# One decoder layer in float32: the MLP's engine orders drawn anew, its sums moved to VectorE, its activations loaded in pieces

### Which function is being tuned?

```
x = x + gt1 * mix
h = _rmsnorm(x, g2n) * (1 + sc2) + sh2
x = x + gt2 * (jnp.square(jax.nn.relu(h @ w_up)) @ w_down)   # w_up 1024 x 4096, w_down 4096 x 1024
```

### What does the change do?

1. GpSimd no longer works in the norm stage and in w_up. The 12 activation sums of the norm stage (`t3`, `t1`, `t4`), the four activation sums of each p (`x_sum`) and the four weight sums of each p (`wsum`) run on VectorE. For w_down GpSimd keeps the weight sums from stage 17 on.
2. `v1` writes to a buffer of its own, `VB`, in the place where TB4 lay; the fourth sum is written over `B21`.
3. The lists of VectorE and ScalarE in the norm stage and in w_up are drawn anew. ScalarE reads c11 out earlier, and relu and square are apart.
4. The last p of w_up does not go through DRAM: its operands are written straight into `XX` (`x_out`). The groups of w_down take the pairs in the order 0, 7, 1, 2, ... 6 (`k_group`), so that the last pair comes second, with 7 loads in place of 14.
5. TensorE waits for each of the 7 operands of a group by itself (`ring[i]`), not for all 14 loads. The loads for the next group are issued two operands in each stage, not all 14 in the first.

Buffers, and the new helpers:

```diff
-XPOS = (1, 5, 4, 3, 2, 6, 0)
+XPOS = (0, 5, 4, 3, 1, 6, 2)
...
-    B22, TB4 = RS[:, 0, :], RS[:, 1, :]
+    B22, VB = RS[:, 0, :], RS[:, 1, :]
...
+    def x_out(p, i, x):
+
+        if isinstance(p, int) and p == UP - 1:
+            return xd(1, i)[:, 1, x, :]
+        return XS[:, XPOS[i], x, :].bitcast(F32R)
...
+    def k_group(g):
+
+        if isinstance(g, int):
+            return 0 if g == 0 else UP // 2 - 1 if g == 1 else g - 1
+        return g - 1
```

SyncE, from the last p of w_up on, and in each stage of w_down; then TensorE's wait:

```diff
         p = UP - 1
+        load_xd(0, 0, 0, 7 * p + 1)
         sp.wait_ge(s["wl5"], 7 * UP)
         load_down(0, 0, 0, 0)
         load_down(1, 1, 0, 1)
+        for i in range(1, 7):
+            load_xd(0, 0, i, 7 * p + i // 2 + 1)
         store_t(p - 1)
-        for i in range(7):
-            load_xd(0, 0, i, 7 * p + i // 2 + 1)
...
-                elif d == 0 and not last:
-                    for i in range(7):
-                        load_xd(g + 1, 1 - b, i, 7 * (P0 - 1) + i + 1)
+                if not last:
+                    for i in ((0, 1), (2, 3), (4, 5), (6,))[d]:
+                        load_xd(g + 1, 1 - b, i, 7 * (UP + 4 * g) + i + 1)
...
-                    if d == 0 and i == 0:
-                        pe.wait_ge(xdi[b], 112 * (g - b) + 224)
+                    if d == 0:
+                        pe.wait_ge(ring[i], ring_count(g, i))
```

ScalarE's list in one p of w_up:

```diff
-                relu2(p - 1, 3, B12)
+                relu5(p - 1, 3, B12)
+                act.wait_ge(s["rl5"], 3 * p)
+                square5(p - 1, 4, B12)
                 s1_copy(p, UB[:])
-                thi(p - 1)
+                thi(p - 1, 0)
+                thi(p - 1, 1)
...
             w(0)
+            c11(p)
+            if not first:
+                thi(p - 1, 2)
+            act.wait_ge(s["c11c"], p + 1)
+            square5(p, 1, B11)
+            if not first:
+                thi(p - 1, 3)
+            bhi(p, 0, B11, 1)
+            w(1)
+            w(2)
+            w(3)
             act.wait_ge(s["t22c"], p + 1)
...
+            relu5(p, 1, B22)
             w(4)
             act.wait_ge(s["c21c"], p + 1)
-            relu2(p, 2, B21)
+            relu5(p, 2, B21)
+            w(5)
+            act.wait_ge(s["rl5"], 3 * p + 1)
+            square5(p, 2, B22)
+            act.wait_ge(s["rl5"], 3 * p + 2)
+            square5(p, 3, B21)
             bhi(p, 4, B21, 3)
-            w(5)
+            bhi(p, 6, B22, 2)
```

VectorE: the norm stage from the third operand on, the sums, and the list in one p of w_up:

```diff
+        t3(0)
+        xlo(4, 0)
+        for k in range(1, 4):
+            hb(k, 1)
+            hb(k + 4, 1)
+            t3(k)
             xlo(4, k)
...
+        t2(0)
         for k in range(4):
-            t2(k)
             xlo(2, k)
+            if k < 3:
+                t2(k + 1)
             xlo(1, k)
+        t1(0)
+        for k in range(4):
+            if k < 3:
+                t1(k + 1)
+            xlo(3, k)
...
+            out, a, b = ((TB1, B12, B11), (TB2, B22, B12), (TB3, B22, TB1), (B21, B21, TB3))[j]
+            dve.tensor_tensor(out, a, b, ALU.subtract).then_inc(s["tt5"], 1)
...
+                if j == 0:
+                    dve.wait_ge(w5d_in[0] if last else s["w5_in"], 16 if last else 16 * P0 + 16)
+                    dve.wait_ge(s["wl5"], 7 * P0)
...
                 t12(p - 1)
                 up_lo(p, 6)
-                blo(p - 1, 3, TB1)
-                blo(p - 1, 2, TB2)
+                x_sum(p - 1, 0)
+                x_sum(p - 1, 1)
+                x_sum(p - 1, 2)
+                tlo(p - 1, 0)
+                x_sum(p - 1, 3)
                 u2(p)
-                blo(p - 1, 1, TB3)
-                blo(p - 1, 5, TB4)
                 v1(p)
+                wsum(0)
+                t22(p)
+                tlo(p - 1, 1)
+                wsum(1)
+                tlo(p - 1, 2)
+                wsum(2)
             w(0)
+            w(1)
             if not first:
-                t22(p)
+                tlo(p - 1, 3)
+            t21(p)
+            wsum(3)
+            w(2)
+            w(3)
+            w(4)
+            blo(p, 0, B11)
+            w(5)
+            blo(p, 4, B21)
             blo(p, 6, B22)
```

More of the change, by code:

```diff
@@ L713, in _ @@
             pool.tensor_tensor(half(k, 0), half(k, 0), RSTD[:, 0:HALF], ALU.mult).then_inc(s["hbp"], 1)
[L714 to L750, removed]
+        pool.wait_ge(s["sum5"], 4 * (UP + 1))
         def down(g, last=False):
@@ L1085, in _ @@
         square(2)
-        for k in range(1, 4):
-            xhi(0, k)
+        xhi(0, 1)
         rms(2)
+        xhi(0, 2)
+        xhi(0, 3)
         for k in range(3):
@@ L1164, in _ @@
         act.wait_ge(s["c12c"], UP)
-        relu2(UP - 1, 3, B12)
+        relu5(UP - 1, 3, B12)
+        act.wait_ge(s["rl5"], 3 * UP)
+        square5(UP - 1, 4, B12)
         s1_copy(UP, UBUF[0])
-        thi(UP - 1)
+        for j in range(4):
+            thi(UP - 1, j)
         def down(g, last=False):
@@ L1221, in ada0 @@
             for n in range(4 * q, 4 * q + 4):
[L1222 removed]
+                pe.wait_ge(ring[n % RING0], 16 * (n // RING0 + 1))
                 for x in range(2):
@@ L2119, in v1, with t22 @@
             dve.wait_ge(s["pd5"], prod(p, 2))
+            if not (isinstance(p, int) and p == 0):
+                dve.wait_ge(s["t22c"], p)
+            dve.tensor_tensor(two(VB), acc(2), two(UB[:]), ALU.add).then_inc(s["v1c"], 1)
+        def t22(p):
+            dve.wait_ge(s["v1c"], p + 1)
+            dve.wait_ge(s["pd5"], prod(p, 3))
             if isinstance(p, int) and p == 0:
@@ L2123, in v1, with x_sum, tlo @@
                 dve.wait_ge(s["tt5"], 4 * (p - 1) + 3)
[L2124 to L2129 removed]
+            dve.tensor_tensor(two(B22), acc(3), two(VB), ALU.add).then_inc(s["t22c"], 1)
+        def x_sum(p, j):
+            if j == 0:
+                dve.wait_ge(s["b5"], 4 * p + 4)
+            if j == 3:
+                dve.wait_ge(s["xl5"], 7 * p + 2)
+            elif isinstance(p, int) and p == 0:
+                dve.wait_ge(s["xl2"], len(XSEQ))
+            else:
+                dve.wait_ge(s["xl5"], 7 * (p - 1) + 4 + j)
+            if j >= 2:
+                dve.wait_ge(s["tt5"], 4 * p + 2 * j - 3)
+            out, a, b = ((TB1, B12, B11), (TB2, B22, B12), (TB3, B22, TB1), (B21, B21, TB3))[j]
+            dve.tensor_tensor(out, a, b, ALU.subtract).then_inc(s["tt5"], 1)
+        def tlo(p, j):
+            blo(p, *((3, TB1), (2, TB2), (1, TB3), (5, B21))[j])
         def t21(p):
@@ L2195, in _ @@
         down_lo(UP, 0, 6)
-        blo(UP - 1, 3, TB1)
-        blo(UP - 1, 2, TB2)
-        blo(UP - 1, 1, TB3)
-        blo(UP - 1, 5, TB4)
+        for j in range(4):
+            x_sum(UP - 1, j)
+        for j in range(4):
+            tlo(UP - 1, j)
         def gate(n):
```

151 lines of the change are left out of this document (75 added, 76 removed).

### What does the profiler show before the change?

How to read it: one execution, slowest core, us unless ns; L and a number is a source line. 1 busy time by engine, 2 the same in 40 slices (tenths; PEclk the granted TensorE clock), 3 DMA queues, 4 the chain that set the end, 5 groups by cost and what they waited for, 6 DMA issues and landing times.

```text
span 1868.2 us, 31598 instructions
## 1 busy us (share of the span) xinstructions
PE 1738.0 (93%) x11702; PEld 1668.8 (89%) x11702; DVE 1021.4 (55%) x1796; ACT 661.7 (35%) x1261; POOL 385.2 (21%) x322
## 2 busy tenths in 40 slices
PE   7999999999999999999999589899899589999997
PEld 3899999999999999999999489899899589999996
DVE  3644325444454445333354886777776356666678
ACT  5443323322333223222233355555555222222223
POOL 0000000000000000000001355555554233434343
PEclk9999999999999999999999789999999789999999
DMA  8444534322233220211233125555556955556532
GB/s 299 136 140 145 182 113 126 98 70 60 74 85 96 79 62 22 79 45 45 81 105 115 35 104 208 209 209 209 209 209 242 360 209 204 217 208 223 209 138 105
DMA packets 211653, 269.29 MB, mean 144 GB/s; under 512 B 18923, under 2 KB 163223, under 8 KB 211590
## 3 DMA queue, kind: packets, MB, share of 16 engines
q1 hardware_dynamic: 204870, 259.79, 40.9%
q10 hardware_dynamic: 6720, 8.67, 1.4%
HBM read 185.74 MB, written 82.68 MB: 144 GB/s over the span
## 4 chain that ended last, share of the span: by engine, by line
PE 64%; DVE 12%; issue 9%; ACT 6%; DMA 4%; POOL 4%; SPq 1%; DVEq 0%; POOLq 0%; ACTq 0%
PE PS L1280 43%; PE PS L1497 11%; DVE WHL L2030 3%; PE PS L1208 2%; POOL RG L735 2%; ACT RG L1113 2%; DMA WR<-in_w_down 2%; PE PS L1333 1%; POOL RS L735 1%; PE PS L1224 1%; DVE RG L1566 1%; ACT RG L1103 1%; ACT RG L1105 1%; DMA XX<-xd_d 1%; DMA RG<-xm_d 1%
## 5 line engine op out<-in xcount | busy, mean ns | idle before, releaser
L1497 PE MATMUL PS<-XX,WHL 128*128 128x264 f32 x5376 | 704.2, 295 | 97.3 <-DVE RS L2124 27.7
L1497 PEld LDWEIGHTS PS<-XX,WHL 128*128 128x128 f32 x5376 | 695.2, 198 | 106.4 <-issue 51.4
L1280 PE MATMUL PS<-XH,whi 128*128 128x352 f32 x1728 | 562.5, 326 | 1.8 <-issue 1.8
L1280 PE MATMUL PS<-XH,wlo 128*128 128x352 f32 x1728 | 555.7, 322 | 0.0
L1280 PE MATMUL PS<-XL,whi 128*128 128x352 f32 x1728 | 555.0, 321 | 0.0
L1280 PEld LDWEIGHTS PS<-XH,whi 128*128 128x128 f32 x1728 | 324.8, 188 | 7.2 <-issue 5.3
L1280 PEld LDWEIGHTS PS<-XL,whi 128*128 128x128 f32 x1728 | 325.6, 188 | 0.9
L1280 PEld LDWEIGHTS PS<-XH,wlo 128*128 128x128 f32 x1728 | 325.0, 188 | 0.0
L685 POOL TENSOR_TENSOR WS_<-WR 128x256 f32<-128x256 f32 (+1 forms) x48 | 52.9, 1103 | 1086.9 <-DMA WR<-in_w_up 1012.3
L1571 DVE TENSOR_TENSOR wlo<-raw,whi 128x1024 fp32r<-128x1024 f32 x72 | 88.0, 1222 | 107.2 <-ACT whi L827 106.3
L2145 DVE TENSOR_TENSOR RG<-RG 128x528 fp32r<-128x528 f32 x80 | 83.2, 1042 | 89.9 <-ACT RG L1113 87.9
(11 more groups left out here) (325 smaller groups left out, 1824.0 us busy)
## 6 DMA issues: line engine op xcount, KB each, us to landing
xd_d<-RG SPq DMA_DIRECT2D x112, 528.0 KB, 2.7
XX<-xd_d SPq DMA_DIRECT2D x112, 528.0 KB, 9.6
raw<-in_w_in SPq DMA_DIRECT2D x64, 512.0 KB, 5.0
araw<-in_w_ada SPq DMA_DIRECT2D x48, 512.0 KB, 5.2
WR<-in_w_up SPq DMA_DIRECT2D x16, 1024.0 KB, 5.5
WR<-in_w_down SPq DMA_DIRECT2D x32, 512.0 KB, 4.3
zp_d<-zr ACTq DMA_DIRECT2D x16, 512.0 KB, 2.7
Z<-zp_d SPq DMA_DIRECT2D x8, 1024.0 KB, 5.8
```

The costliest lines, as they stand in the source:

```text
L1280: ins = pe.matmul(PB[:, bank, 0:BLK], w[:, w0:w0 + P], x[:, k, a0:a1], start=(k == 0 and j == 0), stop=(k == n_k - 1 and j == 2))
L1497: ins = pe.matmul(acc(ACC[i])[:, u, :], w[wx], x[xx], start=(i < 4 and k == 0 and j == 0), stop=(k == n_k - 1 and j == 2), skip_group_chec ...
```

### What were the times without the change?

| | us |
|---|---|
| median of 3 runs (1859.17 to 1861.34) | 1859.27 |
| the profiled execution, its own time | 1869.97 |
| its span, first to last instruction | 1868.2 |
| TensorE busy in the span | 1738.0 |
| VectorE, ScalarE, GpSimd busy | 1021.4, 661.7, 385.2 |
| mean granted TensorE clock, share of full speed | 0.964 |

### What did the forecast say?

The prediction took TensorE as the bound, with waits in the norm stage, w_up, crossing and w_down behind late sums and loads. Savings 8.5 + 37 + 0.5 + 27 + 30 = 103 took 1859.3 to 1756 us, range 1742 to 1786.

### Did it help?

The edit saved 5.4% of the run time.

The changed kernel takes 1759.24 us in the median of 4 runs (1758.67 to 1760.29), the kernel before 1860.3 (1859.17 to 1861.54): a ratio of 0.9457, 95% interval 0.9441 to 0.9474, or 101.1 us less. Forecast were 1756 us, with a range from 1742 to 1786 and a chance of 0.94 for faster.

What follows compares the result with a forecast made beforehand.

Steps and rivals of the forecast that it cites:

- Norm stage, 8.5: Norm stage: with its twelve sums on VectorE, product 0 of p = 1 starts 8.5 us earlier; bounds 5 and 12.
- w_up, 37: w_up, p = 1 to 14: without the wait for `v1` a p takes 20.6 us, saving 37 us; bound 39.
- the 1.5 us that I had added for a lower clock behind the gap before p = 1: Start of w_up: an estimated 1.5 us cost of the lower clock, added to 14 x 20.6 us.
- VectorE binds: Rival in w_up: VectorE's pace sets a p at 21.9 or 25.2 us, total 1776 or 1825 us; chance 0.1.
- the slower rival at the same place: Rival in w_up: VectorE's pace above 0.94 us eats all other savings, at 1.0 giving 1890 us; chance 0.04.
- Last p, 0.5: Last p of w_up: 20.6 us for 21.15, saving 0.5 us.
- Crossing, 27: w_up to w_down, four stages: the 17.5 us operand wait goes, 52.2 us for 79.33, saving 27; bounds 14 and 33.
- the walk: Crossing: VectorE's list followed from the start of the last p, T, with V1 of stage 16 done at T+33.1.
- 2.5 lost to the lower clock, an estimate: Crossing, stage 17: it takes 12.7 us, of which 2.5 are lost to the lower clock.
- w_down, 30: w_down, stages 20 to 43: weight tiles no longer stand behind 14 loads of `XX`, saving 30 us; bounds 22 and 30.
- The missing 30 are six waits: w_down, stages 20 to 43: the 30 us above 245.4 are six waits for weight tiles, one in each group.
- every saving is waiting, and I take it to be equal in both: Whole sum: made on the profiled execution, 1869.97 us, and taken off the median, 1859.27, all savings being waits.

Runs made afterwards that it cites:

- experiment 5: Changed kernel with the twelve half-tile sums of the norm stage (t3, t1, t4) given back to GpSimd: 1764.0 us, ratio 0.9489.
- experiment 4: Changed kernel with the weight sums of w_up, with those of p = 1 and stage 16, given back to GpSimd: 1760.97 us, ratio 0.9465.
- experiment 2: Kernel before with only VectorE's list in w_up re-ordered, `u2`, `v1` and `t22` going earlier: 1837.63 us, ratio 0.9867.
- 8: Changed kernel without the buffer `VB`, `v1` written into B22 in place again: 1761.0 us, ratio 0.9481.
- experiment 10: Changed kernel with only VectorE's list at the crossing redrawn, V1 of stage 16 made between the last activation sums: 1762.85 us, ratio 0.9479.
- 7: Changed kernel with the last p through DRAM again, natural pair order, 14 loads, stores of p = 15 ahead of the residual loads: 1769.56 us, ratio 0.9522.
- 6: Changed kernel with TensorE waiting for all seven operands at the first product of a w_down group: 1761.93 us, ratio 0.9489.
- experiment 12: Changed kernel, unchanged, run again beside three others on one chip: 1761.01 us, ratio 0.9478.
- 3: Kernel before with only the operand loads paced, two for each stage from group 1 of w_down on: 1837.19 us, ratio 0.9874.
- Experiment 1: Kernel before, unchanged, run and profiled once more: 1860.12 us, ratio 0.9991, profiled execution 1863.49 us.
- 11: Changed kernel with only the first two residual loads issued ahead of the four stores of p = 14: 1757.78 us, ratio 0.9455.

### Why was the prediction right, step by step?

- **Norm stage, 8.5: right.** From the first reciprocal (1032.90 before, 1031.14 after) to p = 1 it is 65.6 us before and 57.1 after: 8.5. By experiment 5, 4.55 of it is the sums' move and 1.57 the other differences behind the first product (51.58 to 50.01 us); experiment 4 gives 1.53 for the weight sums of p = 1, which is nearly all of these. 2.4 come ahead of the first product. One VectorE instruction of 1.85 us is left, beside the three multiplications that GpSimd kept.
- **w_up, 37: the mechanism right, the size 39.4,** just beyond the bound of 39. The period is 20.54 for 20.6, and the 1.5 us that I had added for a lower clock behind the gap before p = 1 did not come: the share is 1.00. Of the 39.4, 12.0 are matmuls that ran at the lower clock behind the waits; the prediction had 10 for that. Order alone gives 23.6 (experiment 2); the move of the weight sums and the buffer `VB` give nothing here while the rest stays (4, 8). The other 15.8 us are the move of the activation sums or ScalarE's new list with c11 earlier, or both; no run separates these. "VectorE binds", and the slower rival at the same place, are out: its pace was 0.63 us. (Beside GpSimd it was 0.85 by the earlier trace rows, not 0.84.)
- **Last p, 0.5: right,** 20.53 for 21.15.
- **Crossing, 27: the mechanism right, the size 29.4.** V1 ended 1.0 us later than in the walk, the residual's readout began at T+38.8 for 38.5, stage 17 0.2 us later. Mis-sized was stage 17, 12.7 us with "2.5 lost to the lower clock, an estimate": it took 10.32, as the clock was back by then; experiment 10 shows that stage with the wait in one piece ahead of it, 13.06. Taken back alone, the direct writes and the pairs' order cost 11.4 us (7), the seven waits 4 (6) in the profile, of which the medians show 0.9. The engines moved 405 GB/s through stage 16 in experiment 12, as in the earlier trace rows. The 358 of the Trainium skill's "DMA: Bandwidth & Descriptors", section "Where 436 GB/s comes from", is passed here too.
- **w_down, 30: the mechanism right, and the size in the profile (30.5),** shown to be the pacing alone (3). But "The missing 30 are six waits" is not what the earlier trace rows say: the six waits are 16.2 us, and 14.3 are matmuls at the lower clock, which came back with the waits. In the medians the pacing alone gives 24, 6 less than forecast.
- **The step that failed is "every saving is waiting, and I take it to be equal in both".** Neither half held. Not all was waiting: 12.0 us in w_up, 14.3 in stages 20 to 43 and 4.1 in the crossing (47.92 for 43.79) were TensorE's own time at the lower clock. And the profiled execution of before was 9.7 us above the median of its runs, that of after 0.4. The profiles differ by 110.3 us where I forecast 103: 108.4 in the five stretches, and 1.8 ahead of the norm stage, where nothing changed. The medians differ by 101.1, 2 less than forecast; 1 more of the 3 us between 1756 and 1759.24 is the median before, 1860.3 with a fourth run. The terms were 5 us too small for the profiles, and the profiles' difference 9 too large for the medians: that the forecast came within 3 us is in part luck. Experiment 1 shows where most of the 9.7 lies: 4.8 in w_down, most of it lower clock, and 2.8 before the norm stage.

### What carries over to other kernels?

When an engine's list makes others wait, first re-order it by who is waiting, and only then move work: here the order alone gave 24 us, and one of the moves nothing in w_up. Two waits that end together are one wait: in the profiles each removed alone left the next stage's start where it was, and one made the crossing 2.8 us longer, so take both, and look for the third before counting the gain. Beside a wait count the slower matmuls around it: here they were 30 us of the gain. A saving read off one profiled execution carries that execution's waits and its dips of the clock; profile twice before trusting a term of 30 us to better than 5.

### What the hardware did that I had not expected

- A GpSimd sum of 1.76 us held VectorE up by 1.11 us, nearly twice the 0.62 us for which VectorE does that sum itself (experiment 5).
- What a wait costs at the lower clock depends on what runs behind it: after 4.97 us two products ran slow while the residual was awaited, and stage 17 had clock 1.00 and took 10.32 us; after 7.30 us in one piece ahead of it stage 17 had 0.77 and took 13.06 us (experiments 12 and 10).
- The same stretch at granted clock 1.00 comes in two lengths: a p of 20.53 or 20.49 us (the changed kernel and, unchanged, experiment 12), and stages 20 to 43 of 245.28 or 246.40 us (246.40 in experiments 5, 10 and 11, which leave these stages as they are). No run explains it.
